# A two-layer decode trunk laid out without a layer loop, its output projection of the prompt set among the last decode steps

## The chip, the cores and the metric

The kernel runs on one NeuronCore of a Trainium2 chip. One launch computes both layers of a small hybrid decoder trunk for 512 prompt tokens and 64 sample tokens (8 sequences of 8 new tokens, each with 2048 cached tokens). The metric is the device time of one launch in microseconds (us). The kernel before takes 1318.73 us (median of three runs, 1316.77 to 1320.38).

A NeuronCore has several engines that run their own instruction streams and meet at semaphores: TensorE (PE in the profile; PEld is its weight load), VectorE (DVE), ScalarE (ACT), GpSimd (POOL) and SyncE (SP). Here SP issues every DMA, one after the other, in the order of its program. An engine takes its instructions strictly in order: one that waits holds up all that stand behind it on that engine.

## The reference, cut to what matters

```python
for l in range(DEPTH):                      # DEPTH = 2
    hp, c1, k1, s1 = layer_forward(hp, pos_p, p, ret_zero, RET_CHUNK, mla_attend_prompt)   # 512 tokens
    hs, c2, k2, s2 = layer_forward(hs, pos_s, p, state_ret[l], t_s, attend_s)              # 8 x 8 tokens

def layer_forward(x, pos, p, ret_s0, ret_chunk, attend):
    h = rmsnorm(x, p['norm_w'])             # D_MODEL = 1024
    z = h @ p['w_in']
    ...                                     # split z: retention q, k, v, gate; MLA q latent, c, kpe, gate
    o_r, s_new = retention_scan(q_r, k_r, v_r, ret_s0, ret_chunk)
    o_r = head_groupnorm(o_r, p['ret_gn_w']).reshape(b, t, RET_WIDTH) * jax.nn.silu(g_r)
    ...
    o_a = attend(qn, qp, c, kpe, p).reshape(b, t, MLA_WIDTH) * jax.nn.silu(g_a)
    y = jnp.concatenate([o_r, o_a], axis=-1) @ p['w_out']
    return x + y, c, kpe, s_new
```

For a sample sequence, `attend` gathers 16 pages of 128 cached tokens (a latent of 256 and a rotary key of 64 floats per token) by a page table, makes normed keys from the latents, and attends with 8 queries of 4 heads.

## The kernel before, in words

A layer has four stages. All 512 + 64 tokens are held as five tiles (four of 128 prompt tokens, one of the 64 sample tokens); all matrix products are fp32 split into a high and a low part, so that a product of a prompt tile is three matmuls (high by high, high by low, low by high; L543 to L545).

1. Input projection: 8 column groups by 5 tiles. The weights of a group are loaded raw by SP, ACT copies their high part (`w_hi`), DVE subtracts it from the raw ones (`w_lo`).
2. Mixing: retention and the prompt's MLA.
3. Decode: 8 sequences, each in 8 pairs of pages. `turn_pair` (L941) transposes the latents of a pair into PSUM bank 0; ACT copies their high part (`cT_hi`, L1374), DVE the low part (`cT_lo`, L1847); `pair_keys` (L964) multiplies them into keys; ACT squares the keys (`ksq`, L1387), DVE sums the squares (`kss`, L1864) and scales the scores (`Tn`, L1873). ACT also keeps the rotary scores of a pair (`nope`, `rot`, L1390 and L1392). Pages are double-buffered by sequence: SP loads those of sequences 0 and 1 first (`load_seq`, L455 to L465; 32 DMAs each, some with a register load of the page's number), then those of a later sequence as its buffer comes free. The tail of a sequence (softmax over its 2056 keys, sum over latents) is laid into the pairs of the next sequence; the last sequence's tail (L979 to L1010: the maximum's transpose, its spread, the sums, the divide, the turn) stands by itself. Then `decoded values` (L1050) gives the sample tile's y, and a barrier over the engines ends the stage (`stage_end`, k = 2).
4. Output projection: three column groups (344, 340, 340 columns) by five tiles. ACT and DVE split group 0's weights, which SP has loaded into `wout0` during decode (L485), PE transposes the y of each tile (`turn_tile`, L568) and the products follow; `move_out` and DVE add the old x and SP stores the new x to the output.

Each stage but the last ends in a barrier in which PE, ACT, DVE and POOL drain and count up `stage`. The layer loop is a hardware loop with a second barrier at its end (`layer_end`): each engine reports and waits; SP waits for all, clears the semaphores (113 of them earlier at L506, the rest late) and lets them go. The next layer then loads the output back as x, squares and norms it and begins with stage 1; the weights of its first group and its small weights are loaded at the end of the layer before.

SP's order in stage 3 is: pages of sequence 0 (L470), the store of the retention state, a wait for the barrier after stage 2, pages of sequence 1 (L476), the old x (L480, L481), the four `wout0` loads (L485), pages of the later sequences.

Of the kernel before, what the change touches and what calls it, by code (L numbers as in the profile page):

```python
# [23 lines left out]
FP32 = mybir.dt.float32  # L24
# [92 lines left out]
def build(nc, x_prompt, x_sample, cache_ckv, cache_kpe, state_ret, page_table, norm_w, w_in, q_a_norm_w,  # L117
# [31 lines left out]
    wkb = place("wkb", [P, KC, HW])  # L149

# [20 lines left out]
    at = [A0]
    qt32 = place("qt32", [P, KC, NB, H, NT], FP32, at)
# [10 lines left out]
    D0 = at[0]  # L183
    V = place("V", [P, TILES - 1, HW], FP32, at)
# [6 lines left out]
    pr = place("pr", [P, 2, SEQ], FP32, at)  # L191
    mx = place("mx", [P, 16, 4], FP32, at)
    at[0] = max(at[0], W_HI1 - 4 * DC * GW)
    kpe = place("kpe", [P, TILES, ROPE], FP32, at)
    GATE_AT = at[0]
    gate = place("gate", [P, 2, HW], FP32, at)
    kpe_t = nc.alloc_sbuf_tensor_at("kpe_t", [P, 2, TILES, ROPE], FP32, offset=GATE_AT)
    assert at[0] <= W_HI1
    gate_r = nc.alloc_sbuf_tensor_at("gate_r", [P, 2, HW], FP32, offset=NORM_AT)
# [7 lines left out]
    assert W_HI1 <= S_AT and at[0] <= W_HI1 + 4 * DC * (OG[1] - OG[0])  # L207
# [6 lines left out]
    prT = place("prT", [P, 2, SEQ], FP32, at)  # L214
# [3 lines left out]
    def rope_t(t):  # L218
# [4 lines left out]
    END = nc.sbuf_usable_end // 64 * 64  # L223
    S0_AT = END - 4 * H * NB * DK
    KP_AT = S0_AT - 4 * NPAGE * ROPE
# [3 lines left out]


# [6 lines left out]
          place("kp1", [P, NPAGE, ROPE], FP32, at)]  # L237
    cT_hi = place("cT_hi", [P, 2, 2 * KC, P], FP32R, at)
    cT_lo = place("cT_lo", [P, 2, 2 * KC, P], FP32R, at)
    ksq = place("ksq", [P, 2, 2, HQ + HW], FP32, at)  # L240
    kss = place("kss", [P, 2, HALF, H], FP32, at)
    kss_t = place("kss_t", [P, 2, 2, H], FP32, at)
    krs = place("krs", [P, 2, HALF, H], FP32, at)
    nope = place("nope", [P, 2, NPAGE, HQ], FP32, at)
    rot = place("rot", [P, 2, NPAGE, HQ], FP32, at)
    Pr = place("Pr", [P, 2, KT, HQ], FP32, at)
    m1 = place("m1", [P, P], FP32, at)
    m2 = place("m2", [HQ, 1], FP32, at)
# [1963 lines left out]
```

## Time and profile before

| what | us |
|---|---|
| median of three runs | 1318.73 (1316.77 to 1320.38) |
| profiled execution | 1317.68 |
| its span in the profile | 1315.9 |
| PE busy in it | 1233.2 (94%) |

The profile gives the span of one execution from its first to its last instruction; the time of the execution is 1.78 us longer. The two layers repeat in the trace, the second 655.45 us behind the first. A window row gives, for a stretch, the busy time of each engine with its number of instructions, the mean clock that TensorE was granted (1.00 is 2.4 GHz, 0.5 is 1.2 GHz), the busy share of the DMA engines and GB/s. A timeline row gives the start, the duration, and in brackets how long the engine had been idle and who ended it. Transposes on PE are shown as MATMUL.

### The profile page before, as it was taken

How to read it: one execution, taken by the hardware profiler on the slowest of the kernel's cores; microseconds unless marked ns; L12 is line 12 of the kernel's file. 1: busy time of each engine (PE TensorE's matmuls, PEld its weight loads, DVE VectorE, ACT ScalarE, POOL GpSimd, SP SyncE). 2: the span in 40 equal slices, each digit the busy share in tenths (PEclk: the TensorE clock that was granted, in tenths of full speed). 3: DMA queues.
4: the chain of work that ended last, by engine and by line, in shares of the span. 5: the costliest groups of instructions: out<-in, count | busy, mean ns of one | idle time of the engine just before them, and what ended most of it. 6: DMA issues, size and time to landing. Idle time of an engine off the chain costs nothing.

```text
span 1315.9 us, 26653 instructions
## 1 busy us (share of the span) xinstructions
PE 1233.2 (94%) x8624; PEld 1133.5 (86%) x8624; DVE 726.0 (55%) x1322; ACT 530.6 (40%) x1378; POOL 444.7 (34%) x632
## 2 busy tenths in 40 slices
PE   4999999998999999969859999999989999999698
PEld 4999995777999999958859999857789999999598
DVE  5455646655666666644244556556556666666441
ACT  4221234444555555524042121344445555555230
POOL 1024045433544455520020230454335554444200
PEclk9999999999999999989969999999999999999899
DMA  9531104004632322304523311130036232222035
GB/s 314 167 102 52 51 19 114 20 4 105 181 80 80 79 81 80 81 1 121 177 68 102 102 60 44 42 108 3 17 95 191 77 82 79 79 77 75 10 113 190
DMA packets 132780, 115.95 MB, mean 88 GB/s; under 512 B 46513, under 2 KB 127346, under 8 KB 132658
## 3 DMA queue, kind: packets, MB, share of 16 engines
q1 hardware_dynamic: 132658, 114.52, 29.3%
q8 instruction: 52, 0.85, 0.3%
q14 instruction: 70, 0.57, 0.2%
HBM read 103.56 MB, written 13.27 MB: 89 GB/s over the span
## 4 chain that ended last, share of the span: by engine, by line
PE 43%; issue 27%; POOL 17%; POOLq 7%; DVE 3%; ACT 2%; DVEq 1%; DMA 0%; SPq 0%; ACTq 0%
POOL krs L2174 15%; PE ps L543 7%; PE ps L544 7%; PE ps L545 7%; PE ps L637 3%; POOLq L2168 2%; POOLq L2170 2%; PE ps L551 2%; PE ps L552 2%; POOL rstat L2009 2%; PE ps L793 1%; PE ps L816 1%; PE ps L794 1%; PE ps L650 1%; POOLq L2004 1%
## 5 line engine op out<-in xcount | busy, mean ns | idle before, releaser
L1864 DVE TENSOR_REDUCE kss<-ksq 128x8 f32<-128x1024 f32 x128 | 156.0, 1219 | 195.2 <-ACT ksq L1387 195.2
L543 PE MATMUL ps<-w_hi,hT_hi 128*128 128x408 f32 (+2 forms) x704 | 243.7, 346 | 0.1
L544 PE MATMUL ps<-w_lo,hT_hi 128*128 128x408 f32 (+2 forms) x704 | 241.6, 343 | 0.0
L545 PE MATMUL ps<-w_hi,hT_lo 128*128 128x408 f32 (+2 forms) x704 | 240.5, 342 | 0.0
L1387 ACT ACTIVATE ksq<-ps 128x544 f32<-128x544 f32 x256 | 160.0, 625 | 197.9 <-PE ps L964 197.9
L964 PE MATMUL ps<-wq_hi,cT_hi 128*128 128x272 f32 x1024 | 223.7, 300 | 0.0
L2174 POOL TENSOR_TENSOR krs<-kss_t,cst 128x8 f32<-128x8 f32 x128 | 209.4, 1636 | 19.0 <-issue 2.5
L964 PE MATMUL ps<-wq_hi,cT_lo 128*128 128x272 f32 x1024 | 211.8, 288 | 0.0
L964 PE MATMUL ps<-wq_lo,cT_hi 128*128 128x272 f32 x1024 | 211.7, 288 | 0.0
L964 PEld LDWEIGHTS ps<-wq_lo,cT_hi 128*128 128x128 f32 x1024 | 160.6, 188 | 0.0
L964 PEld LDWEIGHTS ps<-wq_hi,cT_lo 128*128 128x128 f32 x1024 | 160.6, 188 | 0.0
L964 PEld LDWEIGHTS ps<-wq_hi,cT_hi 128*128 128x128 f32 x1024 | 158.9, 189 | 0.0
L543 PEld LDWEIGHTS ps<-w_hi,hT_hi 128*128 128x128 f32 x704 | 134.1, 190 | 0.8 <-issue 0.5
L544 PEld LDWEIGHTS ps<-w_lo,hT_hi 128*128 128x128 f32 x704 | 134.2, 191 | 0.1
L545 PEld LDWEIGHTS ps<-w_hi,hT_lo 128*128 128x128 f32 x704 | 134.1, 190 | 0.3
L2167 POOL TENSOR_TENSOR kss_t<-kss,cst 128x8 f32<-128x8 f32 x128 | 27.6, 216 | 244.7 <-DVE kss L1864 244.7
L1113 ACT ACTIVATE z<-ps 64x408 f32<-64x408 f32 x16 | 8.1, 508 | 224.4 <-PE ps L552 224.4
L2003 POOL TENSOR_SCALAR pool_tmp<-stat 128x1 f32<-128x1 f32 (+2 forms) x70 | 18.6, 265 | 231.0 <-ACTq L1097 112.8
L1374 ACT ACTIVATE cT_hi<-ps 128x512 fp32r<-128x512 f32 x128 | 77.9, 609 | 41.7 <-PE ps L941 41.5
L1847 DVE TENSOR_TENSOR cT_lo<-ps,cT_hi 128x512 fp32r<-128x512 f32 x128 | 87.4, 683 | 4.4 <-ACT cT_hi L1374 3.9
L941 PE MATMUL ps<-cst,ckv 128*128 128x128 f32 x512 | 79.7, 278 | 4.2 <-DVE cT_lo L1847 2.7
L1503 DVE TENSOR_SCALAR z<-ps 128x408 f32<-128x408 f32 x64 | 35.3, 577 | 80.6 <-PE ps L545 80.0
(198 smaller groups left out, 2015.8 us busy)
## 6 DMA issues: line engine op xcount, KB each, us to landing
ckv<-in_cache_ckv SPq DMA_DIRECT2D x256, 128.0 KB, 2.0
raw<-in_w_in SPq DMA_DIRECT2D x68, 408.0 KB, 4.2
kp<-in_cache_kpe SPq DMA_DIRECT2D x256, 32.0 KB, 1.8
raw<-in_w_out SPq DMA_DIRECT2D x16, 340.0 KB, 4.1
S<-in_state_ret SPq DMA_DIRECT2D x8, 512.0 KB, 5.8
out<-S SPq DMA_DIRECT2D x8, 512.0 KB, 3.2
z<-out SPq DMA_DIRECT2D x2, 2048.0 KB, 8.6
wqb<-in_w_qb SPq DMA_DIRECT2D x3, 1152.0 KB, 8.4
```

The lines of the kernel that those rows point to most:

```text
L543: pe.matmul(out, a_hi, b_hi, start=first, stop=False)
L544: pe.matmul(out, a_hi, b_lo, start=False, stop=False)
L545: return pe.matmul(out, a_lo, b_hi, start=False, stop=last)
L637: m = pe.matmul(ps[0:n, half, 0:w], qlT[:, t % 2, c, 0:n], wqb[:, c, half * w:(half + 1) * w], start=c == 0, stop=c == QC - 1)
L941: m = pe.transpose(ps[:, 0, (2 * j + c) * P:(2 * j + c + 1) * P], ckv[b][:, 2 * q + j, c * P:(c + 1) * P], ident)
L964: m = pe.matmul(ps[:, 1 + 2 * j + side, 0:CUT], x, w[:, c, w0:w0 + CUT], start=c == 0 and k == 0, stop=c == KC - 1 and k == 2)
L1374: act.activation(cT_hi[:, par, :, :].rearrange("p a n -> p (a n)"), ps[:, 0, :], ACT.Copy)\
L1387: act.activation(ksq[:, q % 2, j, :].rearrange("p (s c) -> p s c", s=2), ps[:, 1 + 2 * j:3 + 2 * j, 0:CUT], ACT.Square).then_inc(kk_sq, 1)
L1503: dve.tensor_scalar(dst, ps[0:n, t, 0:GW], 1.0, None, ALU.mult).then_inc(z_kept, 1)
L1847: dve.tensor_tensor(cT_lo[:, par, :, :].rearrange("p a n -> p (a n)"), ps[:, 0, :], cT_hi[:, par, :, :].rearrange("p a n -> p (a n)").bitc ...
L1864: dve.tensor_reduce(kss[:, hs, 2 * k:2 * k + 2, :], ksq[:, q % 2, :, c0:c0 + HW].rearrange("p j (h k) -> p j h k", h=H), AX.X, ALU.add).th ...
L2174: pool.tensor_tensor(krs[:, hs, c, :], tmp, spread_col(neg_half[:, 0:1]), ALU.pow)\
```

## The change

The layer loop is unrolled in the program: every wait counts on over both layers instead of from zero. The barrier after decode and the one at a layer's end are gone. The copies of x to the output at the start are gone too: the first layer's old x is read from the input.

Three things move work:

- SP clears the semaphores that do not run on right behind the pages of sequence 1, ahead of the old x and `wout0`, and then counts up `fresh`. Behind `wout0` it now loads group 1's weights too (`wout1`, which lies in `z`).
- Group 0's weights are split not at the end but inside the first decode sequence, one quarter behind each of its pairs 4 to 7, into `w0_hi` and `w0_lo`, which have a place of their own now. ACT's first quarter waits for all four `wout0` loads.
- The prompt tiles' y are transposed, and their group 0 products made, among the steps of the last sequence's tail; the sample tile follows when its values are there. The next layer's x is added, squared, normed and first transposed while the last column group's products run.

ACT in the first decode sequence, behind its fifth pair's (q = 4) rotary scores, before:

```order
L1390 ACTIVATE nope_120<-ps 128x32
L1392 ACTIVATE rot_121<-ps 128x64 [waits rotary_scores_in_psum]
L1374 ACTIVATE cT_hi_114<-ps 128x512 [waits rotary_scores_in_psum,page_latents_turned]
L1377 ACTIVATE kpT_130<-ps 128x128 [waits page_kpe_turned]
L1387 ACTIVATE ksq_116<-ps 128x544 [waits page_keys_in_psum,page_keys_summed]
L1390 ACTIVATE nope_120<-ps 128x32
```

and now (`w0_hi` is the high part of `wout0`; the `cT_hi` behind it is that of pair q = 6, counted from 0, as it was before):

```order
L1485 ACTIVATE nope_132<-ps 128x32
L1487 ACTIVATE rot_133<-ps 128x64 [waits rotary_scores_in_psum]
L1510 ACTIVATE w0_hi_76<-wout0_78 128x688 [waits wout0_in]
L1469 ACTIVATE cT_hi_129<-ps 128x512 [waits rotary_scores_in_psum,page_latents_turned]
L1472 ACTIVATE kpT_134<-ps 128x128 [waits page_kpe_turned]
L1482 ACTIVATE ksq_131<-ps 128x544 [waits page_keys_in_psum,page_keys_summed]
L1485 ACTIVATE nope_132<-ps 128x32
```

The split of the first quarter of `wout0` now stands between two copies that decode needs, with a wait for the DMA ahead of it; three further ones follow behind pairs 5 to 7, each with DVE's subtraction.

SP behind the last page of sequence 1, before:

```order
L464 ISA
L464 DMA ckv1_111<-in_cache_ckv 128x256
L479 ISA [waits x_out]
L480 DMA z_49<-out_0 128x4x1024
L481 DMA z_49<-out_1 64x1024
L485 ISA [waits state_out]
L485 DMA wout0_129<-in_w_out 128x2x344
```

and now (ISA x75 are 74 clears and the count of `fresh`):

```order
L490 ISA
L490 DMA ckv1_118<-in_cache_ckv 128x256
L507 ISA x75
L514 DMA z_49<-in_x_prompt 128x4x1024
L515 DMA z_49<-in_x_sample 64x1024
L519 DMA wout0_78<-in_w_out 128x2x344 [waits state_out]
L519 DMA wout0_78<-in_w_out 128x2x344 x3
L521 DMA z_49<-in_w_out 128x2x340 x4
```

The clears moved ahead of the loads of x and `wout0`; four loads of `wout1` (into `z`) follow.

PE in the last sequence's tail, before (`m1` the maxima, `Pr` the probabilities; the last row is the first transpose of y in the output projection, behind the barrier):

```order
L981 MATMUL ps<-cst_50,m1_123 128x128 [waits max_over_tiles]
L985 MATMUL ps<-mdiag_125,cst_50 128x32 [waits max_diagonal]
L993 MATMUL ps<-ckv1_111,Pr_122 32x256 [waits probs_ready]
L993 MATMUL ps<-ckv1_111,Pr_122 32x256 x15
L993 MATMUL ps<-c_new_81,Pr_122 32x256
L1001 MATMUL ps<-cst_50,den_126 128x1 [waits denominators_summed]
L1009 MATMUL ps<-cst_50,on_s_128 128x32 [waits latents_divided]
L1009 MATMUL ps<-cst_50,on_s_128 128x32
L1050 MATMUL ps<-wvb_63,olat_79 64x128 [waits attended_kept]
L1050 MATMUL ps<-wvb_63,olat_79 64x128 x7
L568 MATMUL ps<-cst_50,z_49 128x128 [waits y_ready,stage_done]
```

and a part of the same tail now (`hT` are the turned y of the prompt, L560 to L562 their products with `w0`, L1063 a transpose of y):

```order
L562 MATMUL ps<-w0_hi_76,hT_lo_68 128x344
L992 MATMUL ps<-cst_50,m1_123 128x128 [waits max_over_tiles]
...
L562 MATMUL ps<-w0_hi_76,hT_lo_68 128x344
L996 MATMUL ps<-mdiag_125,cst_50 128x32 [waits max_diagonal]
L1063 MATMUL ps<-cst_50,z_49 128x128 [waits y_lo_kept]
...
L560 MATMUL ps<-w0_hi_76,hT_hi_69 128x344 [waits page_scores_kept,y_lo_kept]
...
L562 MATMUL ps<-w0_hi_76,hT_lo_68 128x344
L1004 MATMUL ps<-ckv1_118,Pr_121 32x256 [waits probs_ready]
L1004 MATMUL ps<-ckv1_118,Pr_121 32x256 x15
L1004 MATMUL ps<-c_new_86,Pr_121 32x256
```

Products of the prompt's tiles now stand between the tail's steps, in an order fixed by the program.

The core of the diff; the semaphores that run on, the barrier, SP, PE's tail, ACT's and DVE's splits, the next layer's norms:

```diff
+    running_sems = [stage, out_done, state_out, norm_in, wsmall_in, xold_in, wout0_in, wout1_in, w_hi_ok, w_lo_ok,
+                    c_turned, c_hi_ok, c_lo_ok, kp_turned, kpT_ok, kk_ps, kk_sq, kk_kept, kk_ss, kk_rs,
+                    qs_ok, rp_ps, rp_kept, ds_ok, m1_ok, m1_turned, m2_ok, mb_ps, sh_ok, pr_ok,
+                    den_ok, den_ps, pv_ps, pv_all, on_ok, ot_ps, pv_ok, dy_ps,
+                    y_ready, y_turned, y_hi, y_lo, out_ps, x_new, out_s_moved] + raw_in + page_in
...
-        eng.wait_ge(stage, len(engines) * (k + 1))
-
-    def layer_end(eng, name):
-
-        eng.drain()
-        eng.sem_inc(arrived[name], 1)
-        eng.wait_ge(go[name], 1)
-        eng.sem_clear(go[name])
+        eng.wait_ge(stage, len(engines) * (2 * L + k + 1))
 
...
             sp.wait_ge(s_ok, S_TILE)
-            sp.dma_start(ret_p[bass.ds(L, 1), 0, :, :, :].rearrange("l h k e -> k (l h) e"),
+            sp.dma_start(ret_p[L:L + 1, 0, :, :, :].rearrange("l h k e -> k (l h) e"),
                          S[:, :, :]).then_inc(state_out, 16)
-            sp.wait_ge(stage, 4 * 2)
+            sp.wait_ge(stage, 4 * (2 * L + 2))
             load_seq(1, 1, None)
 
-            sp.wait_ge(x_out, 16 * X_OUTS)
-            sp.sem_clear(x_out)
-            sp.dma_start(z[:, 0:S_TILE, 0:D], yp_t).then_inc(xold_in, 16)
-            sp.dma_start(z[0:ST, S_TILE, 0:D], ys_t).then_inc(xold_in, 16)
-
-            sp.wait_ge(state_out, 16)
+
+            for s in layer_sems:
+                if s not in running_sems:
+                    sp.sem_clear(s)
+            sp.sem_inc(fresh, 1)
+
+            if L:
+                sp.wait_ge(x_out, 16 * X_OUTS)
+            old_p = yp_t if L else x_prompt[0].rearrange("(t p) d -> p t d", p=P)
...
+            sp.wait_ge(state_out, 16 * (L + 1))
             for k in range(4):
-                sp.dma_start(wout0[:, k, :, :], layer(w_out_t)[:, 2 * k:2 * k + 2, 0:N0]).then_inc(wout0_in, 16)
+                sp.dma_start(wout0[:, k, :, :], w_out_t[L][:, 2 * k:2 * k + 2, 0:N0]).then_inc(wout0_in, 16)
+            for k in range(4):
+                sp.dma_start(wout1[:, k, :, :], w_out_t[L][:, 2 * k:2 * k + 2, OG[1]:OG[2]]).then_inc(wout1_in, 16)
             with sp.Fori(1, NB // 2) as i:
                 load_seq(i * 2, 0, i * 2 - 2)
...
+                    if last and q + 1 == PAIRS:
+                        y_turn(0)
...
+                n = rows(t)
+                if t == S_TILE:
+                    pe.wait_ge(y_ready, L + 1)
+                for half in range(2):
+                    u = 2 * t + half
+                    if u == 0:
+                        pe.wait_ge(c_lo_ok, N_PAIR * (L + 1))
+                    elif u == 1:
+                        pe.wait_ge(kpT_ok, N_PAIR * (L + 1))
+                    else:
+                        pe.wait_ge(y_lo, N_Y * L + u - 1)
...
+            def out_begin(g, t):
+                if g == 0:
+                    if t == 0:
+                        pe.wait_ge(w_lo_ok, N_W * L + 4 * (NG + 1))
+                    pe.wait_ge(y_lo, N_Y * L + 2 * (t + 1))
+
+                    if t < 2:
+                        pe.wait_ge(kk_kept, 2 * N_PAIR * (L + 1) - 1)
+                    elif t < S_TILE:
+                        pe.wait_ge(kk_kept, 2 * N_PAIR * (L + 1))
+                    else:
...
+                sequence(i * 2 + S1, 0, i + 1, i + 1, False, False)
+            last = S1 + NB - 1
+            sequence(last, 1, NB // 2, None, False, True)
+
+            y_turn(1)
+            out_product(0, 0)
+            y_turn(2)
+            out_begin(0, 1)
+            tail_max_turn(last)
+            out_end(0, 1)
+            tail_max_spread(last)
+            y_turn(3)
+            out_begin(0, 2)
+            tail_attend(last, 1)
+            out_end(0, 2)
+            tail_den(last)
+            out_begin(0, 3)
+            tail_turn(last)
+            out_end(0, 3)
+            decoded_values()
+            out_begin(1, 0)
+            y_turn(S_TILE)
+            out_end(1, 0)
+            out_product(0, S_TILE)
+            for t in range(1, TILES):
+                out_product(1, t)
+            for t in range(S_TILE):
+                out_product(2, t)
+            if L + 1 < DEPTH:
+                pe.wait_ge(fresh, L + 1)
+                x_turn(0)
+            out_product(2, S_TILE)
...
+            def split_out(g, chunks=range(4)):
+                n = OG[g + 1] - OG[g]
+                for k in chunks:
+                    if k == 0 and g == 0:
+                        act.wait_ge(wout0_in, 16 * 4 * (L + 1))
+                    if k == 0 and g == 1:
+
...
+                    src = (wout0[:, k, :, :], wout1[:, k, :, :], raw[:, k, :, 0:n])[g]
+                    dst = w0_hi if g == 0 else w_hi[W_PAR[g]]
+                    act.activation(dst[:, 2 * k:2 * k + 2, 0:n], src, ACT.Copy).then_inc(w_hi_ok, 1)
...
+                    if last and q + 1 == PAIRS:
+                        keep_y_hi(0)
                     square_pair(n, seq, b, q, first and q < 2)
...
+                    if first and q >= 4:
+                        split_out(0, (q - 4,))
+
+            keep_pair(S1 * PAIRS, 0, True)
+            sequence(S1, 0, True, False)
...
+            last = S1 + NB - 1
+            sequence(last, 1, False, True)
+
+            keep_y_hi(1)
+            keep_y_hi(2)
             split_out(1)
-
...
+            else:
+                dve.wait_ge(fresh, L)
+                split(0)
+                dve.wait_ge(norm_in, 16 * (L + 1))
+                x_add(2, 1, L - 1)
+                norm(0)
+                x_add(2, 2, L - 1)
+                norm(1)
+                x_add(2, 3, L - 1)
+                keep_x_lo(0)
+                norm(2)
+                x_add(2, S_TILE, L - 1)
+                keep_x_lo(1)
+                norm(3)
+                norm(S_TILE)
...
+            def split_out(g, chunks=range(4)):
+                n = OG[g + 1] - OG[g]
+                for k in chunks:
+                    dve.wait_ge(w_hi_ok, N_W * L + 4 * (NG + g) + k + 1)
+                    src = (wout0[:, k, :, :], wout1[:, k, :, :], raw[:, k, :, 0:n])[g]
+                    hi, lo = (w0_hi, w0_lo) if g == 0 else (w_hi[W_PAR[g]], w_lo[W_PAR[g]])
+                    dve.tensor_tensor(lo[:, 2 * k:2 * k + 2, 0:n], src, hi[:, 2 * k:2 * k + 2, 0:n].bitcast(FP32),
+                                      ALU.subtract).then_inc(w_lo_ok, 1)
...
+                    if first and q >= 4:
+                        split_out(0, (q - 4,))
+                    if last and q + 1 == PAIRS:
+                        keep_y_lo(0)
```

## Rows read from the trace of the kernel before

**Rows 1.** Page, part 1: busy time of each engine over the span.

```profile
PE 1233.2 (94%) x8624; PEld 1133.5 (86%) x8624; DVE 726.0 (55%) x1322; ACT 530.6 (40%) x1378; POOL 444.7 (34%) x632
```

**Rows 2.** Windows: stretch, us, busy PE, PEld, DVE, ACT, POOL; PEclk, DMA, GB/s.

```profile
572.50:597.50 25.00, 10.84 (x75) 6.86 (x76) 12.07 (x22) 5.58 (x11) 2.49 (x4) 0.79 0.17 52
597.50:654.50 57.00, 56.94 (x360) 56.35 (x360) 18.42 (x32) 9.96 (x18) 0.00 (x0) 0.97 0.45 144
654.50:676.60 22.10, 3.83 (x16) 3.04 (x17) 9.94 (x12) 10.98 (x17) 6.33 (x8) 0.60 0.34 116
676.00:680.00 4.00, 4.00 (x16) 3.93 (x17) 3.12 (x5) 1.63 (x3) 0.74 (x2) 0.58 0.00 0
1227.80:1252.90 25.10, 10.94 (x77) 6.88 (x76) 12.09 (x22) 5.68 (x12) 2.57 (x4) 0.79 0.16 50
1252.90:1309.80 56.90, 56.90 (x360) 56.33 (x360) 18.39 (x32) 9.94 (x17) 0.00 (x0) 0.97 0.42 145
```

**Rows 3.** Timeline of PE, tail of layer 0: start us, us, then the instruction.

```profile
572.17 0.33 PE L973 MATMUL ps<-qp_s,kpT 128*128 128x64 f32 x2
...
579.13 0.47 PE L981 MATMUL ps<-cst,m 128*128 128x128 f32 x1 [6.63 <-DVE m L1885]
...
592.08 1.53 PE L568 MATMUL ps<-cst,z 128*128 128x128 f32 x12 [0.91 <-DVEq L346]
...
597.51 0.62 PE L543 MATMUL ps<-w_hi,hT_hi 128*128 128x344 f32 x1
```

**Rows 4.** Timeline of the DMA queue SP, layer 0, first sequences.

```profile
294.14 0.37 SPq L462 DMA_DIRECT2D kp<-in_cache_kpe  x1
...
348.28 0.33 SPq L464 DMA_DIRECT2D ckv<-in_cache_ckv  x1
348.74 0.39 SPq L480 DMA_DIRECT2D z<-out  x1
349.95 2.16 SPq L485 DMA_DIRECT2D wout<-in_w_out  x4
359.66 0.34 SPq L462 DMA_DIRECT2D kp<-in_cache_kpe  x1
```

**Rows 5.** DMA issues: first, then fourth w_out load alone; last figure, us to landing.

```profile
wout<-in_w_out SPq DMA_DIRECT2D x1, 344.0 KB, 9.5
...
wout<-in_w_out SPq DMA_DIRECT2D x1, 344.0 KB, 11.2
```

**Rows 6.** Source line 506, layer 0: duration ns min/median/max, first and last start us.

```profile
L506 SPq EVENT_SEMAPHORE_RANGE_CLEAR  x113: 25/25/49, 625.3 to 631.9; - x113
```

**Rows 7.** Windows while the loads of 4 land (columns as in 2).

```profile
359.00:361.00 2.00, 2.00 (x34) 1.00 (x26) 1.55 (x2) 0.57 (x3) 0.59 (x2) 1.00 1.06 377
361.00:363.00 2.00, 2.00 (x17) 1.92 (x17) 1.81 (x4) 0.77 (x2) 1.72 (x3) 1.00 0.71 214
```

**Rows 8.** Timeline of ACT: fifth pair of the first sequence, then w_out's split.

```profile
329.17 0.23 ACT L1392 ACTIVATE rot<-ps 128x64 f32<-128x64 f32 x1
329.27 0.62 ACT L1374 ACTIVATE cT_hi<-ps 128x512 fp32r<-128x512 f32 x1
...
592.06 2.78 ACT L1434 ACTIVATE w_hi<-wout 128x688 fp32r<-128x688 f32 x4 [9.69 <-DVEq L346]
```

**Rows 9.** Timeline of DVE, the same two places.

```profile
329.23 1.22 DVE L1864 TENSOR_REDUCE kss<-ksq 128x8 f32<-128x1024 f32 x1 [1.92 <-ACT ksq L1387]
330.37 0.41 DVE L1873 TENSOR_TENSOR Tn<-nope,krs 128x256 f32<-128x256 f32 x1
331.37 0.69 DVE L1847 TENSOR_TENSOR cT_lo<-ps,cT_hi 128x512 fp32r<-128x512 f32 x1
...
592.94 3.23 DVE L1973 TENSOR_TENSOR w_lo<-wout,w_hi 128x688 fp32r<-128x688 f32 x4 [1.04 <-ACT w_hi L1434]
```

**Rows 10.** Timeline of PE: two successive pairs begin with these transposes.

```profile
328.54 0.61 PE L941 MATMUL ps<-cst,ckv 128*128 128x128 f32 x4
...
332.28 0.61 PE L941 MATMUL ps<-cst,ckv 128*128 128x128 f32 x4
```

More of the change, by code:

```diff
@@ L279, in build @@
     TURN_AFTER = (-1, 1, 4, 8, 11)
+    BANK = (1, 2, 3, 4, 6)
+    X_BANKS = (0, 5, 7)
+    Y_BANKS = (0, 5)
+    OUT_ORDER = [(0, 0), (0, 1), (0, 2), (0, 3), (1, 0), (0, S_TILE), (1, 1), (1, 2), (1, 3), (1, S_TILE)] \
+        + [(2, t) for t in range(TILES)]
+    NTH = {gt: i + 1 for i, gt in enumerate(OUT_ORDER)}
+    N_OUT = len(OUT_ORDER)
+    N_W = 4 * (NG + 3)
+    N_RAW = NG + 1
+    N_Y = 2 * TILES
+    N_PAIR = NB * PAIRS
+    W_PAR = (None, 1, 0)
     def mix_tile(k):
@@ L408, in _ @@
         load_small(0)
[L409 to L412 removed]
         sp.wait_ge(pages_in, 16)
[L415 to L419 removed]
+        for L in range(DEPTH):
+            for g in range(1, NG):
@@ L610, in latents @@
+            for t in range(TILES):
+                if t >= 1 and t + 1 < TILES:
+                    x_turn(t + 1)
+                tile_product(0, t)
+            for g in range(1, NG):
+                pe.wait_ge(w_lo_ok, N_W * L + g * 4 + 4)
+                for t in range(TILES):
+                    tile_product(g, t)
+            stage_end(pe, L, 0)
             def latents(t):
@@ L1125, in split_keys @@
+            for t in range(2, TILES):
+                keep_x_hi(t)
+            split(1)
+            if L:
+                act.wait_ge(x_out, 16 * X_OUTS * L)
             def split_keys():
-                act.wait_ge(wsmall_in, 16 * SMALL)
+                act.wait_ge(wsmall_in, 16 * SMALL * (L + 1))
                 act.activation(wq_hi[:, :, HQ:HQ + HW], wkb[:, :, :], ACT.Copy).then_inc(wkb_hi_ok, 1)
@@ L1449, in _ @@
+                sequence(i * 2 + S1, 0, False, False)
+            last = S1 + NB - 1
+            sequence(last, 1, False, True)
+            keep_y_hi(1)
+            keep_y_hi(2)
+            split_out(1)
+            tail_exp(last, 1)
+            keep_y_hi(3)
+            keep_y_hi(S_TILE)
+            move_out(0, L)
             split_out(2)
-            for g in range(3):
-                move_out(g)
-            layer_end(act, "scalar")
+            move_out(1, L)
+            if L + 1 == DEPTH:
+                move_out(2, L)
@@ L1475, in _ @@
         dve.wait_ge(const_in, 16)
-        with dve.Fori(0, DEPTH) as L:
-            dve.wait_ge(norm_in, 16)
+        for L in range(DEPTH):
             def norm(t):
@@ new lines, in _ @@
+            x_add(0, 0, L)
+            x_add(0, 1, L)
+            tail_divide(last)
+            x_add(0, 2, L)
+            tail_keep(last)
+            x_add(0, 3, L)
+            decoded_y()
+            keep_y_lo(S_TILE)
+            x_add(1, 0, L)
+            x_add(0, S_TILE, L)
+            x_add(1, 1, L)
+            split_out(2)
+            x_add(1, 2, L)
+            x_add(1, 3, L)
+            x_add(1, S_TILE, L)
+            x_add(2, 0, L)
+            if L + 1 == DEPTH:
+                for t in range(1, TILES):
+                    x_add(2, t, L)
@@ L2014, in _ @@
         pool.wait_ge(cleared, 1)
-        with pool.Fori(0, DEPTH) as L:
+        for L in range(DEPTH):
+            if L:
+                pool.wait_ge(fresh, L)
             for t in range(TILES):
```

609 lines of the change are left out of this document (297 added, 312 removed).

## The prediction

> **What bounds the kernel now.** The page first: PE is busy 94% of the span, no other engine over 55% [rows 1]. Only two things can then matter: stretches where PE idles, which the change may fill, and stretches where PE is full now and could be made to wait. The 40 slices show a dip between the layers and one at the end, so I cut windows there next. From the end of layer 0's last decode pair (572.5) to the first projection of layer 1 (676.6) there are three: the decode tail, 25.00 us with PE busy 10.84 at clock 0.79; the output products, 57.00 us, full, 0.97; the join of the layers, 22.10 us with PE busy 3.83 at 0.60 [rows 2]. Layer 1 begins cold: 4.00 us of products at 0.58. At the end of layer 1 tail and products repeat, 25.10 and 56.90 us [rows 2]. The timeline of PE shows why the tail idles: a chain over DVE and ACT that PE touches in single steps (last pair's rotary 572.17, transpose of the maxima 579.13 after 6.63 us of idleness), then the barrier, the transposes of y at 592.08, the first product at 597.51 [rows 3].
>
> In decode PE is full. Two successive pairs of the first sequence begin at 328.54 and 332.28, 3.74 us apart [rows 10]. So I read who feeds it there, and what the new instructions wait for: the SP queue, then ACT and DVE.
>
> **What the change gives.** With no barrier and the prompt's products among the tail's steps, the 104.1 us from 572.5 to 676.6 shrink towards PE's own work at full clock: 57.0 x 0.97 + 10.84 x 0.79 + 3.83 x 0.60 = 55.3 + 8.6 + 2.3 = 66.2. That is 37.9 us, and 1.7 more if layer 1's first 4.00 us run at full clock instead of 0.58. At the end 82.0 us shrink to 56.9 x 0.97 + 10.94 x 0.79 = 63.8: 18.2 us. Sum 57.8 [rows 2].
>
> PE's order in the tail is fixed, so a late step holds up the products behind it. Products and transposes of the output are 360 instructions in 57 us [rows 2], 0.158 us each, so a prompt tile is 24 of them, 3.8 us. Before the transpose of the maxima PE now has tile 0, half of tile 1 and two sets of transposes, some 7.5 us, against a chain that brought the maxima 6.6 us after the last pair [rows 3]. Later steps are each followed by half a tile. ACT and DVE now also turn y and split group 1 there, so I take off 2 us for waits of 1 us a layer: **56 us**. The bounds: 58.5 with no wait and a slightly better clock, 48 with 5 us of waiting a layer (about the 5.4 us from the transposes of y to the first product [rows 3]).
>
> The barrier's removal has no cost of its own; the copies of x to the output at the start lay beside PE's input projection and I count nothing for them.
>
> **What the change costs.** The split of group 0's weights moved into the first decode sequence. Its work is small: a quarter is 0.70 us on ACT (2.78 for four) and 0.81 on DVE (3.23 for four) [rows 8, 9]; beside 1.22 for `kss` and 0.69 for `cT_lo` it fits into 3.74 us a pair. Its wait is not small. ACT meets it behind the rotary scores of the fifth pair (q = 4), which end at 329.4; the copy that stood next, `cT_hi` of pair q = 6, began at 329.27 [rows 8] and is now queued behind the wait. On DVE the subtraction stands ahead of `kss`, the scaled scores and `cT_lo` of the same pair [rows 9]. PE has what it needs for pair q = 5 only; at 332.28, where it began the next transposes [rows 10], it must wait for that `cT_lo`.
>
> When does `wout0` land? SP issues the 64 page loads of two sequences from 294.14 to 348.28, 0.85 us each, then the old x at 348.74 and four `wout0` loads from 349.95 [rows 4]. The first lands 9.5 us after its issue, the fourth 11.2 [rows 5]: issued at some 351.7, it is there at 362.9, and the DMA engines are full until about then (share 1.06, then 0.71 [rows 7]). In the kernel before nobody asked for it before 592.06 [rows 8]. The change leaves the pages ahead of it and puts 74 clears in front; 113 clears took 6.65 us from the first start to the last [rows 6], 0.059 each, so 4.4 us. `wout0` is complete at 367.3. The layers repeat, so I take the same for layer 1.
>
> From there PE needs the first quarter (0.70 on ACT, 0.81 on DVE), `kss` 1.13 to its successor's start, `Tn` and `Ssc` 1.0, and `cT_lo` 0.69 [rows 8, 9], with some 0.4 between engines: 4.7 us. The stall is 367.3 + 4.7 - 332.3 = 39.7 us. PE is cold after it: after the 22 us join it ran 4.00 us at 0.58 [rows 2], which cost 1.7, taken here as well. **41.4 us a layer, 82.8 in both.** Nothing gives that back: PE was full in all the decode behind it, and pages that come earlier do not shorten full work.
>
> The bounds of this: if the clears cost nothing (SP's queue swallows them behind the DMAs), 37.0 a layer, 74; with the cold stretch doubled and 1 us more for the loads, 44.1 a layer, 88.
>
> A rule bears on the four `wout1` loads that now stand right behind. The rows show the four `wout0` loads landing in the order of their issue, 359.5 to 362.9 [rows 4, 5]. The Trainium skill, "DMA: Bandwidth & Descriptors", section "Queues, rings and completion order", says that a DMA engine takes the descriptors of one queue in ring order; by that rule loads issued later cannot push `wout0` back and the cost stays 82.8. Without it the loads would share, which is a rival below.
>
> **The sum.** 1317.7 (the profiled execution) - 56 + 82.8 = **1344 us**. The median of the runs is 1.05 above that execution, which I leave as noise. The kernel breaks even where the wait costs 28 us a layer, that is where `wout0` has landed by 332.3 + 28 - 4.7 - 1.7 = 353.9.
>
> **Rivals.**
> - *The wait does not bite.* `wout0` would have to be there before 329.4, so SP would have to reach it 33 us earlier than before. For it: the loop is gone and page numbers need one register operation less in layer 0. Against: what stands ahead is the same 64 page loads, and clears on top [rows 4, 6]. Then only the gain is left: 1317.7 - 56 = 1262. This is the side that is faster.
> - *The tail stays in series.* The wait bites, and the products do not get among the tail's steps (a first y that is late, or the split of group 1 ahead of the exponentials on ACT). Then the idle part of the tail, 25.0 - 10.8 = 14.2 us a layer, is not won: 1344 + 28 = 1372, or a little less since the 2 us for waits are in it already. Against: the prompt's y needs nothing of the tail.
> - *Loads share.* Four loads of `wout1`, 1.4 MB, at the 377 GB/s of that stretch [rows 7] take 3.7 us; if they shared the engines with `wout0`, it would land so much later in each layer: 1344 + 7 = 1351.
> - *Little changes*, because a wait of 28 us a layer balances the gain: 1318. No row gives such a landing time.
>
> **Chances.** Forecast 0.74 (its own range 1333 to 1356), loads share 0.10, tail in series 0.08, no wait 0.06, little change 0.02. The range: low, 1317.7 - 58.5 + 74 = 1333, and 6 lower in case PE gets one pair further in one layer, or SP's page numbers take less time without the loop's register: 1327; high, 1317.7 - 48 + 88 = 1358, which takes in the sharing of loads. What a measurement of this kernel can tell from no change is 0.3%, about 4 us either way. Faster 0.06, same 0.02, slower 0.92.
>
> **What would show it.** In the profile of the changed kernel: an idle time of PE of about 40 us in the first sequence of each layer, before a transpose of latents, with ACT's first `w0_hi` as the instruction that ended late and itself released by DMA; four `wout0` loads issued some 4 us later than before, against the pages ahead of them; the transposes and products of y beginning within 2 us of the last pair, and layer 1's first projection some 66 us behind layer 0's last pair. The prediction is wrong if `wout0` lands before 350, or if PE finds more work than pair q = 5 while ACT waits. If PE idles over 3 us a layer in the tail, the gain was put too high.

## The result and the profile after

The changed kernel takes 1334.14 us (median of four runs, 1332.52 to 1334.32) against 1318.11 for the kernel before beside it: ratio 1.0117, interval 1.0100 to 1.0135. It is slower by 16 us. The prediction said slower, 1344 us, and gave a range of 1327 to 1358.

PE is busy a little less than before, in a longer span. The page, part 1 [rows 1]:

```profile
PE 1227.0 (92%) x8624; PEld 1132.7 (85%) x8624; DVE 725.6 (55%) x1322; ACT 527.8 (40%) x1377; POOL 443.8 (33%) x632
```

The windows that answer to [rows 2], from the last decode pair of layer 0 to layer 1's first projection, and from layer 1's last decode pair to its last product (columns as there):

```profile
610.90:674.40 63.50, 63.42 (x444) 61.08 (x442) 34.65 (x57) 20.85 (x38) 6.21 (x11) 1.00 0.38 128
1262.80:1324.80 62.00, 61.91 (x428) 59.33 (x426) 25.91 (x47) 11.27 (x22) 2.04 (x3) 1.00 0.15 49
```

The idle time there is gone: PE is busy 63.42 of 63.50 us and 61.91 of 62.00, at full clock, where before these two stretches took 104.1 and 82.0 us. What the kernel lost is in the first decode sequence. The timeline of PE in layer 0, the end of pair q = 5 and the next transposes [rows 10]:

```profile
333.32 0.33 PE L984 MATMUL ps<-qp_s,kpT 128*128 128x64 f32 x2
367.20 1.11 PE L952 MATMUL ps<-cst,ckv 128*128 128x128 f32 x4 [33.55 <-DVE cT_lo L1975]
368.11 0.42 PE L957 MATMUL ps<-cst,kp 128*128 128x128 f32 x1
```

and the waits of PE over the whole program (total us, how often, longest):

```profile
PE ps L952 <- DVE cT_lo L1975: 70.2, 6, 33.5
PE ps L589 <- DVE z L1585: 15.8, 2, 10.5
```

PE idles 33.55 us in layer 0 and 33.27 in layer 1 until DVE's `cT_lo`, which is what the prediction named. (The second row of the waits is not the change's: PE waits for the first normed x at the program's start, in the kernel before as well.) Behind DVE stands ACT, behind ACT the DMA. The timelines of ACT, DVE and SP there [rows 4, 8, 9]:

```profile
330.38 0.23 ACT L1487 ACTIVATE rot<-ps 128x64 f32<-128x64 f32 x1
362.72 0.78 ACT L1510 ACTIVATE w_hi<-wout 128x688 fp32r<-128x688 f32 x1 [32.11 <-DMA wout<-in_w_out]
363.40 0.58 ACT L1469 ACTIVATE cT_hi<-ps 128x512 fp32r<-128x512 f32 x1
```

```profile
363.53 0.87 DVE L2056 TENSOR_TENSOR w_lo<-wout,w_hi 128x688 fp32r<-128x688 f32 x1 [35.01 <-ACT w_hi L1510]
364.32 1.21 DVE L1992 TENSOR_REDUCE kss<-ksq 128x8 f32<-128x1024 f32 x1
365.45 0.41 DVE L2001 TENSOR_TENSOR Tn<-nope,krs 128x256 f32<-128x256 f32 x1
365.94 0.42 DVE L2006 TENSOR_TENSOR Ssc<-rot,Tn 128x256 f32<-128x256 f32 x1
366.46 0.69 DVE L1975 TENSOR_TENSOR cT_lo<-ps,cT_hi 128x512 fp32r<-128x512 f32 x1
```

```profile
294.16 0.38 SPq L488 DMA_DIRECT2D kp<-in_cache_kpe  x1
```

```profile
345.02 0.33 SPq L490 DMA_DIRECT2D ckv<-in_cache_ckv  x1
349.57 0.40 SPq L514 DMA_DIRECT2D z<-in_x_prompt  x1
...
350.61 2.21 SPq L519 DMA_DIRECT2D wout<-in_w_out  x4
352.87 5.24 SPq L521 DMA_DIRECT2D z<-in_w_out  x4
```

ACT finished the rotary scores of q = 4 at 330.6 and sat for 32.11 us until the fourth `wout0` load had landed. Then the chain ran as written: the split's first quarter, `kss`, the two steps of the scores, `cT_lo`, PE.

The two traces can be divided by five marks on PE: the first transposes of latents of each layer, the last rotary matmul of each layer, and the end of the last product.

| stretch | before, us | after, us | difference |
|---|---|---|---|
| start to layer 0's first transposes of latents | 307.66 | 307.34 | -0.3 |
| decode, layer 0 (to its last rotary matmul) | 264.51 | 303.23 | +38.7 |
| from there to layer 1's first transposes of latents | 390.87 | 348.97 | -41.9 |
| decode, layer 1 | 264.51 | 302.95 | +38.4 |
| from there to the last product | 82.27 | 62.30 | -20.0 |
| the rest of the span | 6.08 | 5.91 | -0.2 |

The sum is 14.8, the difference of the spans (1330.7 and 1315.9). One piece of work changed sides: the eight transposes of tile 0's y now stand ahead of the last rotary matmul, so that the last pair takes 4.54 us instead of 3.69. That puts 0.85 us of each layer into the longer decode and takes it from the stretch behind.

### The profile page after: what moved, and what is told of

The parts are those of the page before. It is cut to its first block, busy times and chain, and to the rows that moved or that the text cites. A ratio compares the mean times of both kernels' runs of the same rounds, so it can differ in the third digit from the quotient of the medians.

```text
span 1330.7 us, 26092 instructions
## 1 busy us (share of the span) xinstructions
PE 1227.0 (92%) x8624; PEld 1132.7 (85%) x8624; DVE 725.6 (55%) x1322; ACT 527.8 (40%) x1377; POOL 443.8 (33%) x632
## 4 chain that ended last, share of the span: by engine, by line
PE 73%; issue 9%; SPq 7%; DVE 3%; DMA 2%; POOL 2%; ACT 1%; POOLq 1%; DVEq 1%; ACTq 0%
PE ps L975 26%; PE ps L560 7%; PE ps L561 6%; PE ps L562 6%; PE ps L952 4%; PE ps L646 3%; PE ps L1004 2%; SPq L474 2%; SPq L488 2%; SPq L490 2%; PE ps L568 2%; PE ps L569 2%; DMA wout<-in_w_out 2%; POOL rstat L2158 1%; PE ps L984 1%
## 5 line engine op out<-in xcount | busy, mean ns | idle before, releaser
L560 PE MATMUL ps<-w_hi,hT_hi 128*128 128x408 f32 (+2 forms) x704 | 242.4, 344 | 0.0
L562 PE MATMUL ps<-w_hi,hT_lo 128*128 128x408 f32 (+2 forms) x704 | 238.9, 339 | 0.0
L975 PE MATMUL ps<-wq_hi,cT_hi 128*128 128x272 f32 x1024 | 226.6, 303 | 0.0
L975 PEld LDWEIGHTS ps<-wq_lo,cT_hi 128*128 128x128 f32 x1024 | 163.3, 191 | 0.0
L975 PEld LDWEIGHTS ps<-wq_hi,cT_hi 128*128 128x128 f32 x1024 | 161.8, 192 | 0.0
L952 PE MATMUL ps<-cst,ckv 128*128 128x128 f32 x512 | 80.9, 281 | 71.6 <-DVE cT_lo L1975 70.2
L560 PEld LDWEIGHTS ps<-w_hi,hT_hi 128*128 128x128 f32 x704 | 132.5, 188 | 1.5 <-issue 1.2
L562 PEld LDWEIGHTS ps<-w_hi,hT_lo 128*128 128x128 f32 x704 | 132.4, 188 | 0.2
L952 PEld LDWEIGHTS ps<-cst,ckv 128*128 128x128 f32 x512 | 61.4, 156 | 78.8 <-DVE cT_lo L1975 71.2
```

Of the source, the lines that this page charges most:

```text
L560: pe.matmul(out, a_hi, b_hi, start=first, stop=False)
L562: return pe.matmul(out, a_lo, b_hi, start=False, stop=last)
L952: m = pe.transpose(ps[:, 0, (2 * j + c) * P:(2 * j + c + 1) * P], ckv[b][:, 2 * q + j, c * P:(c + 1) * P], ident)
L975: m = pe.matmul(ps[:, 1 + 2 * j + side, 0:CUT], x, w[:, c, w0:w0 + CUT], start=c == 0 and k == 0, stop=c == KC - 1 and k == 2)
```

## The experiments

The theory was that ACT's wait for `wout0` in the first sequence costs 77 us and hides a gain of 62. The rivals: the split's own work or the new layout slows decode; the loads share the DMA engines; the gain comes from the barriers alone. Every kernel was timed beside the kernel before, which took 1318.0 us beside the first four, 1319.9 beside the next four and 1318.2 beside the last two; small differences between kernels of different groups are therefore read from the marks on PE.

**The split in the last sequence.** Loads untouched, ACT's and DVE's split moved behind pairs 2 to 5 of the last sequence:

```diff
-                    if first and q >= 4:
-                        split_out(0, (q - 4,))
+                    if last and 2 <= q <= 5:
+                        split_out(0, (q - 2,))
```

> The changed kernel with one thing moved: the split of group 0's weights stands behind pairs q = 2 to 5 of the last decode sequence instead of pairs 4 to 7 of the first; the loads are untouched. Theory (ACT's wait for wout0 is the whole loss, 77 us of the two layers by the two traces): no wait, the split's work is hidden beside full PE, 1334 - 77 = 1257 us, and PE without an idle time over 3 us in decode. Rival (the split's own work on ACT and DVE, 0.7 and 0.8 us a quarter, or the rest of the unrolled layout slows decode): the loss moves with it, above 1300 us.

Measured: 1263.22 us (ratio 0.9582, 0.9560 to 0.9604). The waits of PE, where the 70.2 us have shrunk to the 2.7 that the kernel before also has at the start of decode:

```profile
PE ps L952 <- DVE cT_lo L1975: 2.7, 2, 1.4
```

The split's work is not the loss, its place is. The expectation was 6 us too low: decode is still 3.8 and 4.7 us longer than before. The distances between the rotary matmuls say where: the first pair of each layer took 1.5 us more, which other kernels show with and without the change (last section); two pairs of the last sequence that now share ACT and DVE with the split 0.3 each; the last pair 5.2 instead of 3.7 us, with y's first transposes in it; and in layer 1 one pair of sequence 1 took 1.1 us more.

**The clears behind the loads.** The 74 clears and `fresh` follow the `wout1` loads:

```diff
-            for s in layer_sems:
-                if s not in running_sems:
-                    sp.sem_clear(s)
-            sp.sem_inc(fresh, 1)
...
             for k in range(4):
                 sp.dma_start(wout1[:, k, :, :], w_out_t[L][:, 2 * k:2 * k + 2, OG[1]:OG[2]]).then_inc(wout1_in, 16)
+            for s in layer_sems:
+                if s not in running_sems:
+                    sp.sem_clear(s)
+            sp.sem_inc(fresh, 1)
```

> The changed kernel with the 74 semaphore clears and the count of fresh moved behind the wout0 and wout1 loads on SP. Theory (each us of the landing of wout0 costs one us a layer): the clears took 4.1 us from first to last start, so wout0 lands 4.1 us earlier in each layer, 1334 - 8 = 1326 us. Rival (the clears run beside transfers that are late anyway, or the landing is not what PE waits for): 1334 within 2 us.

Measured: 1326.51 us (ratio 1.0061, 1.0043 to 1.0078), 7.6 below the changed kernel. SP took 53.2 and 51.8 us in the two layers from the first page load to the first `wout0` load, where the changed kernel took 56.45 and 56.40: 3.3 and 4.6 us less, around the 4.1 of the clears. Counted from the first transposes of latents, ACT could go on 2.7 and 4.2 us earlier than in the changed kernel, and decode is 2.7 and 3.9 us shorter. So the landing counts nearly one for one. In layer 0 the loads were issued at 348.35 and ACT went on at 361.05:

```profile
348.35 2.27 SPq L514 DMA_DIRECT2D wout<-in_w_out  x4
```

```profile
361.05 0.78 ACT L1509 ACTIVATE w_hi<-wout 128x688 fp32r<-128x688 f32 x1 [30.96 <-DMA wout<-in_w_out]
```

**`wout0` ahead of sequence 1's pages.** Everything else as in the change:

```diff
+            sp.wait_ge(state_out, 16 * (L + 1))
+            for k in range(4):
+                sp.dma_start(wout0[:, k, :, :], w_out_t[L][:, 2 * k:2 * k + 2, 0:N0]).then_inc(wout0_in, 16)
             load_seq(1, 1, None)
...
-            sp.wait_ge(state_out, 16 * (L + 1))
-            for k in range(4):
-                sp.dma_start(wout0[:, k, :, :], w_out_t[L][:, 2 * k:2 * k + 2, 0:N0]).then_inc(wout0_in, 16)
```

> The changed kernel with the four wout0 loads (and the wait for the retention state's store) ahead of the pages of sequence 1 on SP; the split stays where the change put it. Theory (landing time decides): wout0 is issued at about 323 and lands at about 329 to 332, ACT asks at 330.6, so at most 2 us of waiting a layer are left and the time is 1257 to 1265 us; the pages of sequence 1 come some 3 us later, which they can afford. Rival (ACT waits for something else, or the pages of sequence 1 become late): over 1280 us, in the second case with PE idle at the start of sequence 1.

Measured: 1263.50 us (ratio 0.9586, 0.9565 to 0.9606). The loads were issued from 321.77, and ACT found them there: its split follows the rotary scores without an idle time, some 33 us before it could in the changed kernel. PE waits 1.33 us at the same transposes instead of 33.55:

```profile
329.02 0.23 ACT L1487 ACTIVATE rot<-ps 128x64 f32<-128x64 f32 x1
329.13 0.79 ACT L1510 ACTIVATE w_hi<-wout 128x688 fp32r<-128x688 f32 x1
```

```profile
333.63 0.66 PE L952 MATMUL ps<-cst,ckv 128*128 128x128 f32 x4 [1.33 <-DVE cT_lo L1975]
```

This kernel and the one with the late split remove the wait from opposite ends, by earlier data and by a later question, and come out 0.3 us apart. The two together show that the loss is this wait, and not the place of the work or the order of the loads.

**`wout1` later.** The four loads behind `wout0` moved behind the pages of all sequences:

```diff
-            for k in range(4):
-                sp.dma_start(wout1[:, k, :, :], w_out_t[L][:, 2 * k:2 * k + 2, OG[1]:OG[2]]).then_inc(wout1_in, 16)
             with sp.Fori(1, NB // 2) as i:
                 load_seq(i * 2, 0, i * 2 - 2)
                 load_seq(i * 2 + 1, 1, i * 2 - 1)
+            for k in range(4):
+                sp.dma_start(wout1[:, k, :, :], w_out_t[L][:, 2 * k:2 * k + 2, OG[1]:OG[2]]).then_inc(wout1_in, 16)
```

> The changed kernel with the four wout1 loads behind the pages of all sequences on SP instead of right behind wout0. If loads issued later cannot push wout0 back (ring order): 1334 within 2 us, ACT's first split at the same time as before. If the loads share the DMA engines: wout0 lands up to 3.7 us earlier in each layer, down to 1327 us.

Measured: 1334.15 us (ratio 1.0118, 1.0100 to 1.0137); the changed kernel took 1334.14. From the first `wout0` issue to ACT's split:

```profile
351.36 2.29 SPq L519 DMA_DIRECT2D wout<-in_w_out  x4
```

```profile
363.44 0.78 ACT L1510 ACTIVATE w_hi<-wout 128x688 fp32r<-128x688 f32 x1 [34.65 <-DMA wout<-in_w_out]
```

12.08 us without `wout1` behind, 12.11 with it (350.61 to 362.72 above); in layer 1 11.89 and 12.17. Sharing would have cost up to 3.7 us; the loads issued later pushed the earlier ones back by 0.3 us at most. This agrees with the rule of the Trainium skill that the prediction cited ("DMA: Bandwidth & Descriptors", section "Queues, rings and completion order"), that a DMA engine takes the descriptors of one queue in ring order.

**The wait alone.** The kernel before, and one wait more:

```diff
                     if q == 3 and not first:
                         tail_exp(seq - 1, 1 - b)
+                    if first and q == 4:
+                        act.wait_ge(wout0_in, 16 * 4)
```

> The kernel before with one instruction more and nothing else: ACT waits for the four wout0 loads behind the fifth pair of the first sequence, where the changed kernel waits. Theory (the wait alone is the loss): wout0 is there at 362.9, cT_hi and cT_lo follow, PE goes on at some 364.3 instead of 332.3, 32.0 us, and some 2 us for the cold clock: 34 a layer, 1318 + 68 = 1386 us. Rival (the loss needs the split's work, the clears or the unrolled layout): under 1350 us.

Measured: 1379.86 us (ratio 1.0446, 1.0422 to 1.0469), 60 us slower by one instruction that computes nothing. ACT there in layer 0:

```profile
329.77 0.23 ACT L1392 ACTIVATE rot<-ps 128x64 f32<-128x64 f32 x1
360.91 0.60 ACT L1374 ACTIVATE cT_hi<-ps 128x512 fp32r<-128x512 f32 x1 [30.91 <-DMA wout<-in_w_out]
```

The rival falls. The expected 68 was 4 a layer too much. The trace shows where most of that went: in layer 0 the last load was there at 360.9 and not at 362.9 (11.8 us behind the first issue at 349.10, where [rows 4, 5] had led to 12.95), and ACT asked 0.6 us later. The pair behind the wait took 34.96 us instead of 3.74, 31.2 more, with the lower clock behind the wait in it. In layer 1 it took 29.0 more, behind a first pair that was 1.5 us slower.

**The tail in series.** From the kernel with `wout0` ahead, on PE (ACT and DVE in the same order):

```diff
-            y_turn(1)
-            out_product(0, 0)
-            y_turn(2)
-            out_begin(0, 1)
             tail_max_turn(last)
-            out_end(0, 1)
             tail_max_spread(last)
...
             decoded_values()
+            y_turn(1)
+            out_product(0, 0)
+            y_turn(2)
+            out_product(0, 1)
```

> The kernel with wout0 ahead of sequence 1's pages (1263.5 us), with the prompt's transposes (but tile 0's) and products of group 0 behind the last sequence's tail on PE, ACT and DVE instead of among its steps. Theory (the products fill the tail's idle time, 14.2 us a layer in the windows of the kernel before, up to 20 at the end of the program by the two traces): 1263.5 + 28 to 36 = 1292 to 1300 us. Rival (the gain comes from the barriers and the unrolled layout): under 1275 us.

Measured: 1292.72 us (ratio 0.9793, 0.9768 to 0.9817), 29 us above the kernel that it is made from, 14.6 a layer. The timeline of PE shows the 6.63 us before the maxima's transpose again, to the hundredth [rows 3]:

```profile
582.63 0.47 PE L992 MATMUL ps<-cst,m 128*128 128x128 f32 x1 [6.63 <-DVE m L2010]
...
585.92 3.64 PE L1004 MATMUL ps<-ckv,Pr 128*32 128x256 f32 x32 [1.50 <-ACT Pr L1489]
```

By the marks on PE the stretch to layer 1 is 13.0 us longer than in its parent and the stretch to the end 15.9, against 14.2 us of idle time in each tail of the kernel before. So setting the products among the tail's steps is worth about the tail's idle time. Of the 20.0 us won at the end this leaves 4.1 to what is not put back here: the barrier behind decode, the transposes of y that waited for it, the split of the weights.

**The join in series.** From the same kernel, the last group's additions, the norms and x's first transposes behind all products:

```diff
-                x_turn(0)
             out_product(2, S_TILE)
+            if L + 1 < DEPTH:
+                x_turn(0)
...
                 dve.wait_ge(norm_in, 16 * (L + 1))
+                dve.wait_ge(out_ps, N_OUT * L)
+                x_add(2, 0, L - 1)
                 x_add(2, 1, L - 1)
```

> The kernel with wout0 ahead of sequence 1's pages (1263.5 us), with the last column group's additions, the next layer's norms and its first transposes behind all products of the layer instead of among them; no barrier is put back. Theory (the join's idle time of PE was this chain, 13.3 + 3.5 + 1.6 = 18.3 us in the kernel before, the barrier a part of it): 1263.5 + 10 to 18 = 1274 to 1282 us, with PE idle before the first transpose of x in layer 1. Rival (it was the barrier and the counts): within 3 us of 1263.5.

Measured: 1270.68 us (ratio 0.9621, 0.9600 to 0.9642), 7.2 more, below the theory's 10 to 18 and above the rival's 3. By the marks on PE the stretch between the layers is 8.3 us longer than in its parent. PE waits 4.24 us for the first normed tile, where the kernel before waited 13.32; DVE's norm begins 1.88 us after the additions that stand ahead of it, where it began 10.30 us after:

```profile
643.16 4.22 PE L589 MATMUL ps<-cst,z 128*128 128x128 f32 x16 [4.24 <-DVE z L1586]
```

```profile
641.82 1.28 DVE L1586 SCALAR_TENSOR_TENSOR z<-z,rstat,norm_b 128x1024 f32<-128x1024 f32 x1 [1.88 <-POOL rstat L2160]
```

The same places in the kernel before:

```profile
667.77 1.97 PE L568 MATMUL ps<-cst,z 128*128 128x128 f32 x8 [13.32 <-DVE z L1483]
673.18 1.12 PE L568 MATMUL ps<-cst,z 128*128 128x128 f32 x4 [3.45 <-DVE z L1483]
```

```profile
666.43 1.28 DVE L1483 SCALAR_TENSOR_TENSOR z<-z,rstat,norm_b 128x1024 f32<-128x1024 f32 x1 [10.30 <-POOL rstat L2009]
```

So the join's gain has several parts. Overlapping the norms with the last group is worth some 8 us. Another 10.30 - 1.88 = 8.4 lay between the last addition and the first norm, where the kernel before has its barrier; no run put that barrier back alone. In the same place the kernel before loads ACT's function table again, which the unrolled program does only once, at its start:

```profile
662.86 1.28 ACT L1096 ACT_TABLE_LOAD   x1 [7.92 <-issue]
```

PE's two later idle times there, 3.45 and 1.55 us, do not come back either.

**DVE's subtractions one pair later**, on the kernel with `wout0` ahead, to find what is left of its stall:

```diff
-                    if first and q >= 4:
-                        split_out(0, (q - 4,))
+                    if first and q >= 5:
+                        split_out(0, (q - 5,))
...
                     sum_pair(n, b, q)
+                    if first and q + 1 == PAIRS:
+                        split_out(0, (3,))
```

> The kernel with wout0 ahead of sequence 1's pages, with DVE's subtractions one pair later (quarters 0 to 2 behind cT_lo in pairs 5 to 7, quarter 3 behind kss of pair 7). Theory (the rest of the stall, 1.5 us at pair 5 and 0.5 at pair 7 in each layer, comes from DVE's subtraction ahead of kss): 1263.5 - 4 = 1260 us, no idle time of PE over 0.5 us in the first sequence. Rival (it comes from ACT's copy ahead of cT_hi): 1263.5 within 1.5 us.

Measured: 1262.04 us (ratio 0.9565, 0.9545 to 0.9585). The median alone can't tell the theory's 1260 from the rival's 1263.5; the trace can. The first sequence runs at 3.74 us a pair again without an idle time behind its first pair, where the parent had pairs of 5.28 and 4.26 in each layer: 4.2 us came out, so the rest of the stall did come from DVE. But 3.4 us went to a new wait in the last pair of sequence 1, most of it in layer 1:

```profile
987.37 0.65 PE L952 MATMUL ps<-cst,ckv 128*128 128x128 f32 x4 [2.50 <-DMA ckv<-in_cache_ckv]
```

**The page numbers first.** The `wout0` loads had pushed sequence 1's pages back; their first four page numbers are now read ahead of SP's wait:

```diff
                     numbers = [load_page(seq, b, k * QPAGES + n) for n in range(QPAGES)]
+                    if k == 0 and head is not None:
+                        head()
...
-            sp.wait_ge(state_out, 16 * (L + 1))
-            for k in range(4):
-                sp.dma_start(wout0[:, k, :, :], w_out_t[L][:, 2 * k:2 * k + 2, 0:N0]).then_inc(wout0_in, 16)
-            load_seq(1, 1, None)
+            def load_w0():
+                sp.wait_ge(state_out, 16 * (L + 1))
+                for k in range(4):
+                    sp.dma_start(wout0[:, k, :, :], w_out_t[L][:, 2 * k:2 * k + 2, 0:N0]).then_inc(wout0_in, 16)
+            load_seq(1, 1, None, head=load_w0)
```

> The kernel with DVE's subtractions one pair later (1262 us), with the page numbers of sequence 1's first quarter read on SP ahead of the wait for the retention state's store and the wout0 loads. Theory (with wout0 ahead of them the pages of sequence 1 have become the late thing: PE idle 2.5 us before a transpose in sequence 1 of layer 1, ended by a page load): these pages come some 2 us earlier, no idle time over 1 us in sequence 1, 1262 - 3 = 1259 us, wout0 at most 0.5 us later. Rival (the pages are late for the transfers, not for their issue): 1262 within 1.5 us.

Measured: 1260.39 us (ratio 0.9559, 0.9534 to 0.9584). Beside it on the same chip, the kernel before this edit once more:

> The kernel with DVE's subtractions one pair later once more, on the same chip and beside the same runs as the one above, to compare the two: 1262 us, idle before a transpose in sequence 1 of layer 1 of 2 to 3 us.

Measured: 1262.30 us (ratio 0.9582, 0.9554 to 0.9611). The waits of PE for pages, with the page numbers first and without:

```profile
PE ps L955 <- DMA ckv<-in_cache_ckv: 0.6, 1, 0.6
```

```profile
PE ps L952 <- DMA ckv<-in_cache_ckv: 2.1, 2, 1.2
```

The wait is 0.6 us where this execution of the kernel without the edit has 2.1, and the one above had 3.0. The medians differ by 1.9 us, but the two intervals overlap, so that the time fell is not shown. The version with the page numbers first is the lowest that was run, 58 us below the kernel before and 74 below the changed one.

## Why the prediction came out as it did

Its mechanism was right: PE stops at the transposes behind pair q = 5, ACT's `w0_hi` is the late instruction, the DMA releases it, and the gain at the tail and the join is real and smaller than the loss. The wait alone brought 60 us of loss, and the two ways of removing the wait show the gain. Two terms of the sum were mis-sized, the loss too high by 5.6 us and the gain too low by 5.9; both erred towards a slower kernel, and together they are the distance from 1344 to the 1332.52 of the profiled execution.

- **The landing of `wout0`: 367.3 said, 362.7 measured.** The prediction kept the page loads at 0.85 us each. In the changed kernel they ran from 294.16 to 345.02, 50.9 us instead of 54.1, which pays for most of the clears (345.4 to 349.5, 4.1 us where 4.4 were said): the loads were issued 0.7 us later than before, not 4.4. The low end of its range had allowed for that. How much of it is the missing loop stays open: the same loads took 52.7 and 51.8 us in the looped kernel with the wait alone, and 50.4 to 51.9 in three unrolled kernels. Three single issues of about 1.5 us instead of 0.33 lie in the 54.1, one of 1.34 in the 50.9; that is most of the difference. The rest of the 4.6 is the landing of the fourth load, 0.8 us sooner than the sum of issue and landing from [rows 4, 5].
- **The chain behind the landing: 4.7 said, 4.5 measured** (362.72 to 367.20). The lower clock behind it: 1.7 said, 2.2 measured (the pair took 35.7 us more, of which 33.55 idle; from 367.20 to 370.50 the granted clock was 0.50).
- **PE came to the wait at 333.65, not at 332.28.** The first pair of the layer was 1.5 us slower. That made the wait shorter by as much, since the landing sets its end; it is no cost of its own in this kernel. The kernel with `wout1` later had the fast first pair in both layers, a longest wait of 36.1 us and the same time. A term that was missing is 0.55 us at pair 7, where PE waits for DVE once more.
- **The loss: 82.8 said, 77.2 measured** (38.7 and 38.4). In layer 0 that is 35.7 in the pair with the wait, 1.5 in the first pair, 0.55 at pair 7 and the 0.85 of tile 0's transposes.
- **The gain: 56 said, 61.9 measured** (41.9 and 20.0, each with the 0.85 of the transposes that moved out). No wait was left on PE in the tail or the join, so the 2 us taken off for its fixed order were wrong. And PE's own work was put too high, 66.2 and 63.8 us where 63.4 and 61.9 were needed: 0.85 of each difference is tile 0's transposes. For the other 1.9 and 1.0 the guess is that the busy time in tail and join, which comes from isolated steps [rows 3], counts some of their length that work set close together hides. No run tested that.

The four rivals did not come true: the wait bit, the tail did not stay in series, the loads did not share, and the two sides did not balance. The break-even of 28 us a layer was close to what the runs bear out (62 / 2 = 31).

One statement on the kernel before was loose: it reads the output back only as the old x of the residual; the next layer's norms take x from where the additions left it, and no load of x stands between the layers.

## What to carry to other kernels

When work is moved into a stretch where the bound engine is full, ask first not what it costs but what it waits for, and who stands behind the wait: here 0.7 us of copying cost 36 us a layer because it asked for data whose load stood behind 64 others. The DMA queue's order is as much a part of such a move as the engine's; moving four loads ahead turned 16 us of loss into 55 us of gain. A single wait put into the kernel before tells the price of a place, roughly, before anything else is written: 30 us a layer here, against 36 in the change.

## What the runs showed of the hardware

The first pair of decode takes 5.75 us from the first transposes to the rotary matmul in both layers of the kernel before, and 7.28 us in both layers of the changed one, with the clock lower there. The same window before, then after:

```profile
309.00:314.00 5.00, 4.21 (x35) 4.21 (x36) 1.38 (x2) 2.05 (x7) 0.00 (x0) 1.00 0.44 112
```

```profile
309.00:314.00 5.00, 4.53 (x25) 4.53 (x26) 1.11 (x2) 1.48 (x4) 0.00 (x0) 0.66 0.40 113
```

Inside the second one the granted clock is 0.52 from 310 to 313, near the lower of its two levels, and 1.00 from 313.6 on. Ahead of it PE waits 0.73 and 1.36 us in both kernels; before, then after:

```profile
307.66 0.66 PE L941 MATMUL ps<-cst,ckv 128*128 128x128 f32 x4 [0.73 <-DVEq L346]
309.79 0.66 PE L941 MATMUL ps<-cst,ckv 128*128 128x128 f32 x4 [1.36 <-DVE cT_lo L1847]
```

```profile
307.34 0.66 PE L952 MATMUL ps<-cst,ckv 128*128 128x128 f32 x4 [0.73 <-DVEq L386]
309.47 0.66 PE L952 MATMUL ps<-cst,ckv 128*128 128x128 f32 x4 [1.36 <-DVE cT_lo L1975]
```

This does not go with the change. In the twelve profiles of this case the first pair takes 5.7 us in 11 layers and 7.2 to 7.3 in 13, with the same two waits ahead of it: 5.75 in both layers of the kernel with `wout1` later, 5.74 and 7.29 in the kernel before with the wait alone. So the same short idle times were followed by a lower granted clock in one case and not in another, at 1.5 us each. What decides it stays open.
